# Constant products on TensorE on both sides of the variance in three layer norms of a decoder trunk

## The chip, the cores and the metric

The kernel runs on one core of a Trainium2 chip. The metric is the device time of one execution in microseconds (us). Five engines work beside each other: TensorE (PE; PEld is its loading of weights), VectorE (DVE), ScalarE (ACT), GpSimd (POOL) and SyncE (SP), which here only issues transfers. TensorE's clock has two levels, 2.4 and 1.2 GHz; the profile shows the granted clock as a share of the higher one (1.00 and 0.50).

## What is computed

Two layers of a hybrid decoder trunk over 304 tokens (272 of a prompt, 8 times 4 samples) at a width of 1024. Layer 0 has retention and mLSTM heads, then a SwiGLU; layer 1 has gated DeltaNet and GLA heads, then a mixture of 8 experts of which each token takes 2. After each half layer comes a norm over the width:

```python
def _layer_norm(x, g, b):
    mu = x.mean(-1, keepdims=True)
    var = jnp.square(x - mu).mean(-1, keepdims=True)
    return (x - mu) * lax.rsqrt(var + LN_EPS) * g + b
...
x = _layer_norm(ALPHA * x + h, p['ln0_mix_g'], p['ln0_mix_b'])   # n0m_
x = _layer_norm(ALPHA * x + f, p['ln0_ffn_g'], p['ln0_ffn_b'])   # n0f_
x = _layer_norm(ALPHA * x + h, p['ln1_mix_g'], p['ln1_mix_b'])   # n1m_
```

The fourth norm is made on token rows by other code and is not touched.

## The kernel before

Activations lie with the width on the partitions: `zT` and `xT` are 8 slices of 128 x 304, and a sum over the width is a product with a constant matrix whose entries are 1/1024 (`meanD`, a part of the table `cc`, as is the identity `ident`). Weight products are made three times on split operands (`mm3`: high times high, lines L612 to L614); a plain product of f32 operands is one call in the code and two records in the trace. Each engine has its own instruction list in the order of the code, and the engines meet at semaphores; PE's order is written out by hand.

Each of the three norms goes through the engines in turn:

- PE, `ln_sum` (L731): the means, 8 calls, most of them between other work, into one bank of PSUM.
- DVE (L2164): takes the mean off, in four chunks of two slices. ACT (L1470): squares each chunk into `mix` and signals `sq`.
- PE, `ln_var` (L739): 8 calls over the squares; it waits for a chunk before each pair.
- ACT (L1472, L1473): logarithm and exponential, each with a load of its table, give the reciprocal deviation.
- DVE (L2169, L2176) scales `zT`, in two halves of four slices, then applies gain and bias to `xT`; ACT (L1479) and DVE (L1898) make the split copies `x_out` or `x_in`.

What PE does next differs. After `n0m_` it is the first hidden block of the SwiGLU (L612, from `x_out`). After `n0f_` it is `narrow(1)` (L606), a product of 8 calls with a narrow matrix, four per half of `xT`, and then the first of the projections (`unit1(0)`, L612). After `n1m_` it is the router (L1209, L1211): per half of `xT`, for three groups of tokens (128, 128 and 48), four calls whose moving operand is 8 columns wide, then transposes of `xT` to token rows (L592). The router's logits go to a long chain on DVE that picks experts, a gather of tokens, and the expert products (L1271 to L1276), whose weights `u_raw` SP loads as earlier ones are used up. While `n1m_` runs, ACT and DVE also split the first two weight tiles of the experts (L1656, L2509).

Of the kernel before, what the change touches and what calls it, by code (L numbers as in the profile page):

```python
# [85 lines left out]
def build(nc, I, O):  # L86
# [63 lines left out]
    def s(name):  # L150

        kind = WHERE.get(name, (name, 0))[0]
        if kind not in sems:
            sems[kind] = ctx.enter_context(nc.semaphore(kind))
        return sems[kind]

    def at(name, n):

        return s(name), n + WHERE.get(name, (name, 0))[1]

    with ctx:
# [3 lines left out]
        def sb(name, shape):  # L165

            n = 8 * -(-math.prod(shape[1:]) // 8)
            t = nc.alloc_sbuf_tensor_at(name, shape, F32, offset=SBUF0 + 4 * words[0])
            words[0] += n
            return t  # L170
# [10 lines left out]
        cc = sb("cc", [128, 512])  # L181
# [23 lines left out]
        PS = ctx.enter_context(nc.psum_tensor("PS", [128, 8, 512], F32))  # L205

        def const(table, name):
            a, n = table[name]
            return (cc if table is CC else cst)[:, a:a + n]

        ident, meanD, meanE, ones = (const(CC, n) for n in ("ident", "meanD", "meanE", "ones"))
# [376 lines left out]
        def _(pe):  # L588
            mm = PEE.matmul
# [134 lines left out]

            def ln_sum(p, ks, ready, count):

                for k in ks:
                    pe.wait_ge(*at(ready, count - KT + k + 1))  # L730
                    last = mm(PS[:, LNB[p], 0:T], meanD, zT[:, k, :], start=k == 0, stop=k == KT - 1)  # L731
                if KT - 1 in ks:
                    last.then_inc(s(p + "mean"), 1)

            def ln_var(p):
                for k in range(KT):
                    if k % 2 == 0:
                        pe.wait_ge(*at(p + "sq", k // 2 + 1))
                    last = mm(PS[:, LNB[p] + 1, 0:T], meanD, mix[:, k, :], start=k == 0, stop=k == KT - 1)  # L739
                last.then_inc(s(p + "var"), 1)  # L740

            def mean_between(p, count):

                return lambda t: ln_sum(p, {1: range(4), 3: range(4, 6)}.get(t, ()), "b_ev", count)

            def ffn():
# [4 lines left out]
                def half(e, is_last):  # L751
                    for j in range(FT):
                        pe.wait_ge(*at("f0_lo", e * UN + (UC + j + 1)))
                        pe.wait_ge(*at("f0_hid_ev", e * FT + max(j, 1)))
                        for gu in range(2):
                            for k in range(KT):
                                if (j, gu, k) == (0, 0, 4):
                                    pe.wait_ge(*at("xlo", 6))
                                w = [gu_parts(j, part)[:, gu, k, :] for part in range(2)]
                                last = mm3(PS[:, 2 * (j % 2) + gu, 0:T], w, [x[0][:, k, :], x[1][:, k, :]], k == 0, k == KT - 1)  # L760
                        last.then_inc(s("f0_hid_pe"), 1)
                    for d in range(KT):
                        pe.wait_ge(*at("f0_lo", e * UN + (UC + FT + d + 1)))
                        pe.wait_ge(*at("f0_down_ev", e * KT + d + 1))
                        for j in range(FT):
                            if d == 0 and j >= FT - 2:
                                pe.wait_ge(*at("f0_hid_ev", e * FT + j + 2))
                            w = [down_parts(d, part)[:, j, :] for part in range(2)]
                            last = mm3(PS[:, 4 + d % 4, 0:T], w, [hsplit[0][:, j, :], hsplit[1][:, j, :]], j == 0, j == FT - 1)
                        last.then_inc(s("f0_down_pe"), 1)  # L770
                        if is_last and d >= 2:
                            ln_sum("n0f_", [d - 2], "f0_down_ev", 4 + FE * KT)

                over_halves(half)
                ln_sum("n0f_", [6, 7], "f0_down_ev", 4 + FE * KT)
                ln_var("n0f_")

            def rotate(half):
# [189 lines left out]
            for n in range(36, 40):  # L968
                out_unit(n, lambda d: OBANK[d], lambda d: OFREE[d])
                if n == 38:  # L970
                    ln_sum("n0m_", range(2), "a_ev", 40)
            ln_sum("n0m_", range(2, KT), "a_ev", 40)
            ln_var("n0m_")
            pe.wait_ge(*at("xlo", 5))
            ffn()
# [111 lines left out]
            for i, (a, n) in enumerate(TILES):  # L1087
# [18 lines left out]
                if i < 2:  # L1106
                    for h in range(H):
                        last = mm(PS[:, 5, 128 * h:128 * h + 128], ktg[:, i, 128 * h:128 * h + 128], rhsk[:, i, 128 * h:128 * h + 128],
                                  start=True, stop=True)
                    last.then_inc(s("g_spe"), 1)  # L1110
            pe.wait_ge(*at("g_wev", 3))
            for b, h in enumerate(range(H)):
# [5 lines left out]
                for b_ in range(NB):  # L1118
                    last = mm(PS[:, b, TP + 4 * b_:TP + 4 * b_ + 4], stA[:, 4 * b_ + h, :], qe[:, h, TP + 4 * b_:TP + 4 * b_ + 4],
                              start=False, stop=b_ == NB - 1)  # L1120
                last.then_inc(s("g_o"), 1)
            for h in range(H):
# [8 lines left out]
                for j, b in enumerate(GPAIRS[h]):  # L1131
                    last = mm(PS[:, b, :], ktg[0:R2, 2, kc], ub[h % 2][0:R2, 1 + 4 * j:5 + 4 * j, :].rearrange("p a b -> p (a b)"),
                              start=True, stop=True)
# [37 lines left out]
            for h in range(H):  # L1171
# [3 lines left out]
                for i in (2, 0, 1):  # L1175
                    a, n = TILES[i]
                    mm(PS[:, h, a:a + n], vtl[0:n, i, 128 * h:128 * h + 128], attl[0:n, h, a:a + n], start=i == 2, stop=False)
                for c in range(1, 5):
                    n = 64 if c < 4 else PR2
                    mm(PS[:, h, 64 * c:64 * c + n], sc[:, c - 1, p, :], q2[:, h, 64 * c:64 * c + n], start=False, stop=False)  # L1180
                for b in range(NB):
                    last = mm(PS[:, h, TP + 4 * b:TP + 4 * b + 4], stG[:, 2 * b + p, :], q2[:, h, TP + 4 * b:TP + 4 * b + 4],
                              start=False, stop=b == NB - 1)
# [15 lines left out]
            group(1, xsplit["out"], lambda t: [at("l_stu", 4)], between=mean_between("n1m_", 4 * GEND))  # L1199
            ln_sum("n1m_", [6, 7], "b_ev", 4 * GEND)  # L1200
            ln_var("n1m_")


# [1601 lines left out]
```

## Time and profile before

| | us |
|---|---|
| median of 3 runs (1542.83 to 1544.66) | 1544.57 |
| profiled execution, its own time | 1545.56 |
| its span in the trace | 1543.7 |
| PE busy | 1423.6 (92%) |
| DVE busy | 977.1 (63%) |
| ACT busy | 744.3 (48%) |
| mean granted clock of PE | 0.922 |

Busy time of PE is not PE at its peak: records of neighbouring products overlap, and at the lower clock the same product is busy for longer. The span is the profiled execution from its first to its last instruction; about 1.9 us of the execution's time lie around it.

### The profile page before, as it was taken

The page shows a single profiled execution, that of the slowest core. Times are in us where ns is not written, and L with a number is a line of the kernel's source. Part 1 is how long each engine was busy: PE and PEld are TensorE (multiplying, and loading weights), DVE is VectorE, ACT ScalarE, POOL GpSimd, SP SyncE. Part 2 cuts the span into 40 slices and gives each one's busy share as a digit, 9 for nine tenths or more (in the row PEclk, how much of TensorE's full clock was granted, in tenths as well). Part 3 has the DMA queues.
Part 4 walks back from the last instruction along what each step waited for, and adds up shares of the span by engine and source line. Part 5 has one row for each costly group of instructions (what it writes and reads, how often), then busy time and mean ns, then how long its engine had stood idle before and what let it go on. Part 6 is the DMA issues. An engine that isn't in the chain of part 4 may idle for free.

```text
span 1543.7 us, 18458 instructions
## 1 busy us (share of the span) xinstructions
PE 1423.6 (92%) x7933; PEld 1240.2 (80%) x7933; DVE 977.1 (63%) x939; ACT 744.3 (48%) x622; POOL 231.3 (15%) x166
## 2 busy tenths in 40 slices
PE   7999999799999789998989767999999999999994
PEld 6898886799999578996676666788888888888883
DVE  4533366554553657742535556688988889888886
ACT  4434322432332674321313325577766777677771
POOL 0110303000000000001222030000000002366562
PEclk9999997899999988998556958999999999999998
DMA  6422634645424122211132528799999996400002
GB/s 242 155 96 82 230 96 129 210 123 184 147 83 144 45 69 69 87 55 55 26 118 79 199 87 313 275 377 372 374 391 379 374 372 236 164 28 14 15 14 97
DMA packets 80891, 254.81 MB, mean 165 GB/s; under 512 B 11569, under 2 KB 47701, under 8 KB 68009
## 3 DMA queue, kind: packets, MB, share of 16 engines
q1 hardware_dynamic: 66008, 224.53, 40.3%
q0 software_dynamic: 14800, 29.10, 6.1%
q8 instruction: 63, 1.03, 0.3%
q14 instruction: 20, 0.16, 0.0%
HBM read 306.09 MB, written 16.70 MB: 209 GB/s over the span
## 4 chain that ended last, share of the span: by engine, by line
PE 79%; DVE 7%; DMA 6%; ACT 5%; issue 3%; POOL 0%; POOLq 0%; SPq 0%; DVEq 0%; ACTq 0%
PE PS L612 11%; PE PS L614 10%; PE PS L613 10%; PE PS L1271 7%; PE PS L1273 7%; PE PS L1276 7%; DMA u_raw<-in_w_moe 4%; PE PS L592 3%; PE PS L1294 2%; PE PS L1298 2%; PE PS L1295 2%; PE PS L1008 2%; ACT u_hi L1656 1%; PE PS L677 1%; PE PS L739 1%
## 5 line engine op out<-in xcount | busy, mean ns | idle before, releaser
L2509 DVE TENSOR_TENSOR u_lo<-u_raw,u_hi 128x2816 fp32r<-128x2816 f32 x144 | 442.1, 3089 | 106.2 <-ACT u_hi L1656 105.8
L1656 ACT ACTIVATE u_hi<-u_raw 128x2816 fp32r<-128x2816 f32 x144 | 367.5, 2561 | 181.7 <-DMA u_raw<-in_w_moe 115.5
L612 PE MATMUL PS<-x_in_hi,p_hi 128*128 128x304 f32 x480 | 159.9, 333 | 10.6 <-DVE x_in_lo L1898 10.6
L613 PE MATMUL PS<-x_in_lo,p_hi 128*128 128x304 f32 x480 | 149.6, 312 | 0.0
L614 PE MATMUL PS<-x_in_hi,p_lo 128*128 128x304 f32 x480 | 149.6, 312 | 0.0
L1271 PE MATMUL PS<-u_hi,xg_hi 128*128 128x512 f32 x576 | 142.5, 380 | 5.6 <-DVE xg_lo L2588 3.2
L1273 PE MATMUL PS<-u_hi,xg_lo 128*128 128x512 f32 x576 | 141.3, 377 | 0.0
L1276 PE MATMUL PS<-u_lo,xg_hi 128*128 128x512 f32 x576 | 140.1, 375 | 0.0
L612 PE MATMUL PS<-x_out_hi,w_parts 128*128 128x304 f32 x416 | 128.2, 308 | 8.5 <-DVE x_out_lo L1898 8.5
L614 PE MATMUL PS<-x_out_hi,w_parts 128*128 128x304 f32 x416 | 127.3, 306 | 0.0
L613 PE MATMUL PS<-x_out_lo,w_parts 128*128 128x304 f32 x416 | 126.8, 305 | 0.0
L1271 PEld LDWEIGHTS PS<-u_hi,xg_hi 128*128 128x128 f32 x576 | 103.4, 191 | 28.2 <-DVE xg_lo L2588 3.9
L1844 POOL DMA_INDIRECT u_raw<-in_w_moe,wpick x48 | 109.6, 2283 | 102.4 <-PE PS L1276 72.2
L1913 DVE TENSOR_TENSOR p_lo<-p_raw,p_hi 128x1024 fp32r<-128x1024 f32 x40 | 50.1, 1257 | 118.1 <-ACT p_hi L1358 118.1
L1273 PEld LDWEIGHTS PS<-u_hi,xg_lo 128*128 128x128 f32 x576 | 102.4, 190 | 21.5
L1276 PEld LDWEIGHTS PS<-u_lo,xg_hi 128*128 128x128 f32 x576 | 101.4, 188 | 21.0
L612 PEld LDWEIGHTS PS<-x_in_hi,p_hi 128*128 128x128 f32 x480 | 95.5, 199 | 18.4 <-DVE x_in_lo L1898 10.6
L1294 PE MATMUL PS<-u_hi,ht_hi 128*128 128x512 f32 (+1 forms) x288 | 107.4, 377 | 1.2 <-issue 1.2
L1295 PE MATMUL PS<-u_hi,ht_lo 128*128 128x512 f32 (+1 forms) x288 | 106.3, 373 | 0.0
L613 PEld LDWEIGHTS PS<-x_in_lo,p_hi 128*128 128x128 f32 x480 | 95.8, 200 | 0.4
L614 PEld LDWEIGHTS PS<-x_in_hi,p_lo 128*128 128x128 f32 x480 | 95.0, 198 | 0.0
L2184 DVE TENSOR_TENSOR w_parts<-wring,w_parts 128x2048 fp32r<-128x2048 f32 x20 | 45.8, 2291 | 67.8 <-ACT w_parts L1490 67.8
(545 smaller groups left out, 2527.5 us busy)
## 6 DMA issues: line engine op xcount, KB each, us to landing
u_raw<-in_w_moe SPq DMA_DIRECT2D x96, 1408.0 KB, 8.5
p_raw<-in_w_first SPq DMA_DIRECT2D x40, 512.0 KB, 3.5
p_raw<-in_w_second SPq DMA_DIRECT2D x28, 512.0 KB, 3.5
dring<-in_ffn_w_down SPq DMA_DIRECT2D x8, 1408.0 KB, 7.1
wring<-in_ffn_w_gate SPq DMA_DIRECT2D x9, 1024.0 KB, 5.5
wring<-in_ffn_w_up SPq DMA_DIRECT2D x9, 1024.0 KB, 8.5
wring<-in_w_out SPq DMA_DIRECT2D x2, 2048.0 KB, 7.7
o_rows<-zT POOLq DMA_DIRECT2D x6, 512.0 KB, 6.0
```

The costliest lines, as they stand in the source:

```text
L612: mm(out, w[0], x[0], start=start, stop=False)
L613: mm(out, w[0], x[1], start=False, stop=False)
L614: return mm(out, w[1], x[0], start=False, stop=stop)
L1271: mm(PSf[:, a:a + w], x_hi, w_hi[:, a:a + w], start=k == 0, stop=False)
L1273: mm(PSf[:, a:a + w], x_lo, w_hi[:, a:a + w], start=False, stop=False)
L1276: last = mm(PSf[:, a:a + w], x_hi, w_lo[:, a:a + w], start=False, stop=k == GUK - 1)
L1294: mm(o, h[0][:, j, :], w_hi[:, a:a + w], start=j == 0, stop=False)
L1295: mm(o, h[1][:, j, :], w_hi[:, a:a + w], start=False, stop=False)
L1656: A(uhi[n % HIS][:], uraw[n % RAW][:], COPY).then_inc(s("u_hi"), 1)
L1844: pool.indirect_dma_start(uraw[n % RAW][:], None, w_rows, bass.IndirectOffsetOnAxis(ap=wpick[:, o, u:u + 1], axis=0), bounds_check=NE * UP ...
L1913: TT(plo[n % PRAW][:], praw[n % PRAW][:], phi[n % PHI][:].bitcast(F32), SUB).then_inc(s("a_lo"), 1)
L2509: TT(ulo[n % RAW][:], uraw[n % RAW][:], uhi[n % HIS][:].bitcast(F32), SUB).then_inc(s("u_lo"), 1)
```

## The change

Three calls that multiply the identity by the whole table `cc` (128 x 512 f32) are put ahead of the variance, behind the last mean, and six behind it. They write PSUM bank 7, which nobody reads before it is written anew. They wait for nothing and signal nothing. All three norms call `ln_var`.

```diff
+            def warm(n):
+
+                for _ in range(n):
+                    mm(PS[:, 7, :], ident, cc[:], start=True, stop=True)
+
...
             def ln_var(p):
+                warm(3)
                 for k in range(KT):
                     if k % 2 == 0:
                         pe.wait_ge(*at(p + "sq", k // 2 + 1))
                     last = mm(PS[:, LNB[p] + 1, 0:T], meanD, mix[:, k, :], start=k == 0, stop=k == KT - 1)
                 last.then_inc(s(p + "var"), 1)
+                warm(6)
```

PE's list at the first norm, before: the last projection (L613, L614), the means, the variance, then the first hidden block.

```order
L613 MATMUL PS<-x_out_lo,p_hi_82 128x304
L614 MATMUL PS<-x_out_hi,p_lo_81 128x304
L731 MATMUL PS<-zT,cc 128x304 x6
L739 MATMUL PS<-mix,cc 128x304 x8
L612 MATMUL PS<-x_out_hi,w_parts 128x304
```

The same place with the change (its lines from 726 on are numbered 5 to 7 higher):

```order
L613 MATMUL PS<-x_out_lo,p_hi_82 128x304
L614 MATMUL PS<-x_out_hi,p_lo_81 128x304
L736 MATMUL PS<-zT,cc 128x304 x6
L730 MATMUL PS<-cc 128x512 x3
L745 MATMUL PS<-mix,cc 128x304 x8
L730 MATMUL PS<-cc 128x512 x6
L612 MATMUL PS<-x_out_hi,w_parts 128x304
```

Nothing else moved: L730 stands once between the means and the variance and once between the variance and the next real work.

At the third norm PE's list before runs from the last product of the mixer's output to the router:

```order
L614 MATMUL PS<-x_out_hi,w_parts 128x304
L731 MATMUL PS<-zT,cc 128x304 x4
L739 MATMUL PS<-mix,cc 128x304 x8
L1209 MATMUL PS<-proj,xT 128x8 x8
L1209 MATMUL PS<-proj,xT 48x8 x4
L1209 MATMUL PS<-proj,xT 128x8 x4
```

And with the change:

```order
L614 MATMUL PS<-x_out_hi,w_parts 128x304
L736 MATMUL PS<-zT,cc 128x304 x4
L730 MATMUL PS<-cc 128x512 x3
L745 MATMUL PS<-mix,cc 128x304 x8
L730 MATMUL PS<-cc 128x512 x6
L1216 MATMUL PS<-proj,xT 128x8 x8
L1216 MATMUL PS<-proj,xT 48x8 x4
L1216 MATMUL PS<-proj,xT 128x8 x4
```

Here too the constants stand between the variance and what waits for the normalized `xT`. The other engines' lists are unchanged.

## Rows read from the trace of the kernel before

**Rows 1.** The chain that ended last: shares of the span by engine

```profile
PE 79%; DVE 7%; DMA 6%; ACT 5%; issue 3%; POOL 0%; POOLq 0%; SPq 0%; DVEq 0%; ACTq 0%
```

**Rows 2.** Timeline at `n0m_`: start, duration (us), engine, line, count [idle before, releaser]

```profile
263.73 3.23 PE L731 MATMUL PS<-zT,cc 128*128 128x304 f32 x12
268.58 4.36 PE L739 MATMUL PS<-mix,cc 128*128 128x304 f32 x16 [1.62 <-ACT mix L1470]
281.30 0.59 PE L612 MATMUL PS<-x_out_hi,w_parts 128*128 128x304 f32 x1 [8.35 <-DVE x_out_lo L1898]
```

**Rows 3.** Stretches at `n0m_`: length, busy of PE, PEld, DVE, ACT, POOL, clock, DMA

```profile
275.00:276.00 1.00, 0.00 (x0) 0.00 (x0) 0.80 (x1) 0.17 (x1) 0.00 (x0) 0.92 1.08 346
286.00:287.00 1.00, 1.00 (x8) 1.00 (x8) 0.00 (x0) 0.00 (x0) 0.00 (x0) 0.96 1.09 346
```

**Rows 4.** Timeline at `n0f_`

```profile
507.03 1.70 PE L731 MATMUL PS<-zT,cc 128*128 128x304 f32 x6
510.35 4.36 PE L739 MATMUL PS<-mix,cc 128*128 128x304 f32 x16 [1.62 <-ACT mix L1470]
520.06 6.74 PE L606 MATMUL PS<-xT,proj 128*80 128x304 f32 x16 [5.35 <-DVE xT L2176]
522.50 1.47 DVE L2176 TENSOR_SCALAR xT<-zT,vec 128x304 f32<-128x304 f32 x4
526.41 0.53 PE L612 MATMUL PS<-x_in_hi,p_hi 128*128 128x304 f32 x1
```

**Rows 5.** Stretches at `n0f_`

```profile
518.00:519.00 1.00, 0.00 (x0) 0.00 (x0) 0.96 (x3) 0.57 (x2) 0.00 (x0) 0.59 0.00 0
525.00:526.00 1.00, 1.00 (x5) 0.58 (x4) 1.00 (x3) 0.76 (x1) 0.00 (x0) 0.99 0.00 0
```

**Rows 6.** Timeline at `n1m_`

```profile
869.66 1.44 PE L731 MATMUL PS<-zT,cc 128*128 128x304 f32 x5
873.93 6.08 DVE L2509 TENSOR_TENSOR u_lo<-u_raw,u_hi 128x2816 fp32r<-128x2816 f32 x2
874.73 6.95 PE L739 MATMUL PS<-mix,cc 128*128 128x304 f32 x16 [3.63 <-ACT mix L1470]
887.03 6.10 PE L1209 MATMUL PS<-proj,xT 128*128 128x8 f32 x32 [5.35 <-DVE xT L2176]
888.25 1.48 DVE L2176 TENSOR_SCALAR xT<-zT,vec 128x304 f32<-128x304 f32 x4
```

**Rows 7.** Stretches at `n1m_` and over the router

```profile
873.00:874.00 1.00, 0.00 (x0) 0.00 (x0) 1.00 (x3) 1.00 (x2) 0.00 (x0) 0.58 0.00 0
880.00:881.00 1.00, 1.00 (x5) 0.75 (x4) 0.02 (x1) 0.00 (x0) 0.00 (x0) 1.00 0.00 0
886.00:887.00 1.00, 0.00 (x0) 0.00 (x0) 1.00 (x4) 0.00 (x0) 0.00 (x0) 0.91 0.00 0
889.00:900.00 11.00, 11.00 (x61) 10.80 (x61) 3.20 (x19) 1.25 (x2) 0.00 (x0) 0.50 0.00 0
```

**Rows 8.** The chain over the router and behind it: start, us, what

```profile
893.65 1.80 PE PS L1209 x8
895.98 0.74 PE PS L1209 x8
896.97 4.49 PE PS L592 x24
...
920.42 2.69 PE PS L1271 x6
...
945.47 9.28 DMA u_raw<-in_w_moe
```

**Rows 9.** Timeline of PE: 128 x 512 products of f32

```profile
1518.24 5.55 PE L1323 MATMUL PS<-mix,arena 128*128 128x512 f32 x12 [0.69 <-ACT mix L1683]
```

**Rows 10.** PEld: weight loads of 128 x 128 for one-column products

```profile
222.75 0.52 PEld L957 LDWEIGHTS PS<-arena 128*128 128x128 f32 x4
```

**Rows 11.** The stretch around rows 10

```profile
222.00:224.00 2.00, 2.00 (x16) 1.93 (x16) 1.11 (x1) 0.80 (x1) 0.00 (x0) 1.00 1.09 373
```


## The prediction

> **What bounds the kernel now.** I read the chain that ended last first: PE holds 79% of it [rows 1], so what PE does or waits for in a norm is paid in full unless something says otherwise. Then I read the timeline around each norm, then the granted clock there in stretches of 1 us, then the chain again between the router and the experts. In each norm PE stands idle twice: while DVE and ACT make the squares, and while ACT and DVE turn the variance into a normalized `xT`.
>
> - `n0m_`: idle 1.62 us before the variance and 8.35 us after it [rows 2]. The clock is full through the first; it falls in the second at about 275.84 (0.92 of that microsecond's mean is 0.84 us at full and the rest at half), 2.9 us after the last variance record ended at 272.94. It is full again at about 286.1 [rows 3]. So 281.3 to 286.1, 4.8 us of the hidden block, run at 1.2 GHz.
> - `n0f_`: idle 1.62 and 5.35 us [rows 4]. The clock falls at about 518.2, 3.5 us after 514.71, and is back at 525.0 [rows 5]: 4.95 us of `narrow(1)` at half rate.
> - `n1m_`: idle 3.63 us before the variance [rows 6]. The clock falls at 873.2, 2.1 us after the means ended at 871.10, and is back at 880.0 [rows 7]; the variance takes 6.95 us where the other two take 4.36. After it idle 5.35 us; the clock falls again at 886.8, and this time stays at 0.50 for the whole router [rows 7], though PE is busy all through.
>
> **The price of the constants.** None of their shape is in the trace with these operands. The variance's 16 records take 4.36 us, the last of them 0.42 of it, so one follows the other after 3.94/15, nearly 0.26 us with 0.1 lost at the start: 0.256 us for 304 columns at full clock (the L731 rows give the same). Scaled to 512 columns that is 0.431 us. The nearest row of that width, the closing product L1323, gives at most (5.55 - 0.59)/11 = 0.451 us with small waits in it [rows 9]. I take 0.431. `warm(3)` is 6 records, 2.59 us; `warm(6)` is 12, 5.17 us. With 0.451 they would be 2.71 and 5.41.
>
> The Trainium skill, page "TensorE: Matmul & The Clock Gate", section "Back-to-back issue gap", gives N/2.4 + 2.5 ns for a product of N columns at full clock, 216 ns at 512. By it the estimate for `warm(3)` would be 1.3 us, which fits into the 1.62 us wait, and 2.6 us for `warm(6)`. The L739 rows disagree: 304 columns of f32 take 256 ns a record there, where the rule gives 129. The row decides.
>
> **`warm(3)`.** At `n0m_` the means end at 266.96 [rows 2]. Then come 2.59 of constants and 16 x 0.256 = 4.10 of variance, which ends at 273.65 and not at 272.94: +0.71 us. The squares don't hide this, since after its first chunk the variance ran without a pause (16 records in 4.36 us), that is, on PE's own pace. ACT's logarithm waits behind the variance, so the whole tail of the norm moves by 0.71. `n0f_` has the same figures (508.73 + 2.59 + 4.10 = 515.42 against 514.71): +0.71. At `n1m_` the constants end at 871.10 + 2.59 = 873.69, before the squares come at 874.73, so they cost nothing there; they leave 1.0 us idle in place of 3.6, and the clock held through 1.62 us elsewhere. The variance then takes 4.36 in place of 6.95: -2.59 us. DVE, whose splits of expert weights run until 880.01 [rows 6], is needed again at 883.94 - 2.59 or so, and is free by then.
>
> **`warm(6)`.** It ends 5.17 us behind the variance.
>
> - `n0m_`: 273.65 + 5.17 = 278.82. The hidden block can start at 281.30 + 0.71 = 282.01, so 3.2 us stay idle. Three of the four falls in these norms came 2.1, 2.9 and 3.5 us after the last wide product, the fourth at 5.2; so the clock probably falls here too, only later. Bounds: it doesn't fall, and all 4.8 us of half rate go (2.4 us saved), or it falls and stays low as long as before (0 saved). I take 3 chances in 4 of a fall, which leaves 3.6 us low and saves 0.6. With the 0.71, this norm is +0.1.
> - `n0f_`: 515.42 + 5.17 = 520.59, against a start of `narrow(1)` at 520.06 + 0.71 = 520.77. The clock stays up. But `narrow(1)` can't use it: its first four calls end at 520.77 + 8 x 0.256 = 522.8, and the second half of `xT` comes at 523.97 + 0.71 + 0.1 = 524.8 [rows 4]. Eight records from there end the issue at 526.85, where `unit1(0)` began at 526.41 before: +0.4 us. Between +0.2 and +0.7.
> - `n1m_`: variance ends at 881.68 - 2.59 = 879.09, constants at 884.26, router from 887.03 - 2.59 = 884.44, at full clock. A router call is bound by its weight load. Before, at 0.50, eight records of 128-wide weights took 1.80 us and eight of 48 took 0.74 [rows 8], so the first half of the router took 2 x 1.80 + 0.74 = 4.34, and the second, from there to 896.97, 5.60. At full clock [rows 11] four such loads take 0.52 us [rows 10], 0.13 each: the first half is 16 x 0.13 + 8 x 0.07 = 2.65 us. It ends at 887.1, and the second half of `xT` comes at 889.73 - 2.59 = 887.14. The eight-column products did not bring the clock back in 9.4 us of steady work before, so I count them as idling for the clock: it falls 2.1 to 5.2 us behind the constants, between 886.4 and 889.5. So the first half runs mostly at full clock, and the second about as before. It ends at 887.2 + 5.6 = 892.8 in place of 896.97: -4.1 us for this norm, variance included. Bounds: -2.6 if the clock falls as the router starts, and -5.5 if it lasts 2 us into the second half, each microsecond of which saves about 0.7.
>
> On this point the Trainium skill, same page, section "What's actually happening", says that "the default state is throttled, and activity releases the throttle". Taken with busy time as activity, the router would lift the clock by itself; the 0.50 through 889 to 900 disagrees [rows 7], and wide constants are then the kind of work that holds it.
>
> **Is it paid out?** The first two shifts lie on PE's chain. The third goes through the logits to the expert products at 920.42. Their weights are a limit later (a wait of 9.28 us for `u_raw` at 945.47 [rows 8]), but those loads are issued as PE frees buffers, so they move with it.
>
> **The sum.** +0.1 + 0.4 - 4.1 = -3.6 us. The profiled execution took 1545.56, so 1541.96 by it; it lies 1.0 above the median of the runs, from which I forecast 1544.57 - 3.6 = 1541.0.
>
> **The rivals.**
>
> - *The router stays slow* (chance 0.27). The clock falls as the router begins or within its first tenths, since its eight columns give PE little to do and the constants ended just before. For it: they never lifted the clock. Against it: the shortest time to a fall was 2.1 us. It leaves 0.1 + 0.4 - 2.6 = -2.1 us, 1542.5, no change that can be told.
> - *The gain of the third norm is not paid out* (0.04). The expert weights' loads would have to be paced by something that doesn't move. Against it: SP issues them on PE's signals. +0.5 us, 1545.1.
> - *The constants take half of what the rows give* (0.03). No row speaks for it. Then there is no delay in the first two norms, but after the variance only 2.6 us are covered, and 5.8, 2.8 and 2.8 us stay idle. The clock falls mostly as before; only the third variance gains: -2.6 us, 1542.0. The Trainium skill's rule quoted above would have it so.
> - *Slower: the constants themselves run at half clock* (0.06). If the clock is low when `warm(6)` begins, 12 records take 10.3 us against waits of 8.35, 5.35 and 5.35: +2.0, +5.0, +5.0, and with the 0.71 twice and the third variance slow as before +13, 1558. It decides from a clock that is low for more than the first microsecond or so of `warm(6)` in the two tight places, where only 0.2 us are spare. Against it: in all three norms the variance itself would run at full clock up to then. A milder form: the records take 0.451, and `warm(6)` ends some 0.05 late, +0.1 in all.
> - The likeliest, as summed: 0.60. Its own range is 1539.3 to 1542.3: the three places differ among themselves by 1.4 us in how soon the clock falls, and each of the terms can be off by about 1.
>
> **How the numbers follow.** A measurement of this kernel can tell about 0.2%, 3.1 us, from no change. The sum lies only 0.5 us beyond this. Of the 0.60, three quarters lie below 1541.5 (0.46), and chance variants with no fall at `n0m_` under the first rival add 0.05: faster 0.51. Slower has the 0.06 of half-clock constants less its mild form, 0.05. The rest, 0.44, is no change. The range for 8 in 10 takes the likeliest down to 1539.0 and the first two rivals up to 1543.8.
>
> **What would show it.** In the profile after: L730 with 18 records per norm, about 0.43 us apart; L745 in three groups of about 4.3 us each, the third at 1.00; the first two groups with no idle time before them and ending 6.7 us behind the means; clock 1.00 at `narrow(1)`, and its second half waiting for `xT`; the router's first half in 2.7 us; from the end of the third norm's means to the first transposes 21.8 us in place of 25.9. Wrong would be: a clock that falls during constants, constants that end behind the data they wait beside, or a router at 0.50 from its first record.

## The result, and the profile after

The changed kernel is faster. Its median is 1537.12 us over 20 runs (1529.34 to 1545.54), that of the kernel before 1542.44 us over 20 (1536.83 to 1548.85); the ratio is 0.9966 with an interval of 0.9952 to 0.9981, that is, 2.9 to 7.4 us less. I forecast 1541.0 in a range of 1539.0 to 1543.8, so the time lies below the range, while the difference forecast, -3.6 us, lies inside the measured interval. The profiled execution took 1538.24 us with a span of 1536.4. One execution of all in this document, of the whole change run again, took 2625.38 us where its 11 others took 1532 to 1546; it counts as slow, and every ratio is of fast executions alone.

The chain that ended last, by engine, for [rows 1]:

```profile
PE 81%; DVE 7%; DMA 4%; ACT 4%; issue 2%; POOL 0%; POOLq 0%; SPq 0%; DVEq 0%; ACTq 0%
```

The timeline after, at `n0m_`, for [rows 2]: start, duration, engine, line, count. L736 is the means, L730 the constants, L745 the variance, L1523 the first SiLU of the hidden block.

```profile
257.68 2.72 PE L736 MATMUL PS<-zT,cc 128*128 128x304 f32 x10
260.24 2.74 PE L730 MATMUL PS<-cc 128*128 128x512 f32 x6
262.82 4.26 PE L745 MATMUL PS<-mix,cc 128*128 128x304 f32 x16
266.91 5.31 PE L730 MATMUL PS<-cc 128*128 128x512 f32 x12
275.39 0.59 PE L612 MATMUL PS<-x_out_hi,w_parts 128*128 128x304 f32 x1 [3.17 <-DVE x_out_lo L1905]
287.09 0.42 ACT L1523 ACTIVATE proj<-PS 128x304 f32<-128x304 f32 x1
```

The variance ends at 267.08, 6.68 us behind the means' end at 260.40 (5.98 before), and the constants behind it leave 3.17 us idle. The clock there, for [rows 3] (the column behind POOL's):

```profile
272.00:275.00 3.00, 0.22 (x1) 0.00 (x0) 3.00 (x4) 2.39 (x5) 0.00 (x0) 1.00 1.08 346
275.00:276.00 1.00, 0.61 (x2) 0.64 (x3) 1.00 (x4) 0.88 (x2) 0.00 (x0) 0.60 1.11 352
276.00:278.00 2.00, 2.00 (x9) 2.00 (x9) 1.76 (x2) 1.63 (x1) 0.00 (x0) 0.50 1.10 347
278.00:279.00 1.00, 1.00 (x7) 1.00 (x6) 0.00 (x0) 0.61 (x1) 0.00 (x0) 0.69 1.10 350
```

It fell 3.0 us behind the constants' end at 272.22 and was back after 3.4 us. The hidden block's first SiLU before, to measure the norm by what PE has done and not by when it starts:

```profile
293.70 0.42 ACT L1516 ACTIVATE proj<-PS 128x304 f32<-128x304 f32 x1
```

From the means' end to it: 26.7 us before (293.70 - 266.96), 26.7 after (287.09 - 260.40). What the constants ahead cost and what those behind gave back about cancel.

At `n0f_`, for [rows 4] and [rows 5]:

```profile
500.42 1.70 PE L736 MATMUL PS<-zT,cc 128*128 128x304 f32 x6
508.62 5.31 PE L730 MATMUL PS<-cc 128*128 128x512 f32 x12
514.13 2.25 PE L606 MATMUL PS<-xT,proj 128*80 128x304 f32 x8 [0.20 <-DVE xT L2183]
518.10 2.27 PE L606 MATMUL PS<-xT,proj 128*80 128x304 f32 x8 [1.72 <-DVE xT L2183]
519.98 0.53 PE L612 MATMUL PS<-x_in_hi,p_hi 128*128 128x304 f32 x1
...
505.00:530.00 25.00, 23.08 (x114) 16.96 (x113) 18.07 (x30) 17.51 (x28) 0.66 (x4) 1.00 0.14 42
```

`narrow(1)` runs at full clock and waits 1.72 us for the second half of `xT`. From the means' end to the first projection 17.9 us, before 17.7.

At `n1m_`, for [rows 6] to [rows 8]:

```profile
867.47 2.21 PE L736 MATMUL PS<-zT,cc 128*128 128x304 f32 x8
873.31 4.36 PE L745 MATMUL PS<-mix,cc 128*128 128x304 f32 x16 [1.06 <-ACT mix L1477]
877.51 5.31 PE L730 MATMUL PS<-cc 128*128 128x512 f32 x12
883.03 2.38 PE L1216 MATMUL PS<-proj,xT 128*128 128x8 f32 x24 [0.20 <-DVE xT L2183]
885.78 1.53 PE L1216 MATMUL PS<-proj,xT 128*128 128x8 f32 x8 [0.38 <-DVE xT L2183]
891.08 5.38 PE L592 MATMUL PS<-cc,xT 128*128 128x128 f32 x24
915.46 2.69 PE L1278 MATMUL PS<-u_hi,xg_hi 128*128 128x512 f32 x6 [2.42 <-issue]
...
868.00:886.00 18.00, 16.36 (x67) 9.82 (x66) 14.81 (x19) 10.51 (x10) 0.00 (x0) 1.00 0.06 27
886.00:887.00 1.00, 1.00 (x8) 1.00 (x7) 0.00 (x0) 0.00 (x0) 0.00 (x0) 0.60 0.00 0
887.00:896.00 9.00, 9.00 (x47) 8.50 (x48) 3.88 (x21) 2.45 (x4) 0.00 (x0) 0.50 0.12 50
```

The clock is full from the means through the variance (4.36 us where it took 6.95) and the router's first half (2.38 us), and falls at about 886.2 in the second. From the means' end at 869.68 to the transposes 21.4 us, before 25.8.

The third norm's gain is paid out as far as the expert weights. The first wait for them on the chain, which ended at 954.75 us before (945.47 + 9.28 [rows 8]), is here:

```profile
940.91 7.85 DMA u_raw<-in_w_moe
```

It ends at 948.76. Counted from the end of the third norm's means, the weights are there after 79.1 us, before after 83.7.

The three norms together give -4.3 us (-0.05 + 0.18 - 4.40), and the two profiled spans differ by 7.3. The other 3.0 us are a balance of stretches in which no instruction had moved. Up to the end of the first norm's means the changed kernel's execution is 6.6 us shorter (260.40 against 266.96), between the second norm and the end of the third one's means it is 5.0 us longer (869.68 - 519.98 against 871.10 - 526.41), from the transposes to the first expert product 0.9 longer, and behind that 2.3 shorter. So a difference of two spans says little about a change of this size. Row of the stretch up to 255 us, before and then after:

```profile
0.00:255.00 255.00, 239.78 (x1425) 207.94 (x1426) 117.96 (x160) 92.18 (x130) 37.60 (x26) 0.94 0.44 143
```

```profile
0.00:255.00 255.00, 241.40 (x1467) 209.63 (x1468) 125.70 (x180) 94.82 (x132) 41.66 (x33) 0.96 0.44 145
```

The same instructions got a mean clock of 0.94 in one execution and 0.96 in the other.

### The profile page after: what moved, and what is told of

The parts are those of the page before. It is cut to its first block, busy times and chain, and to the rows that moved or that the text cites. A ratio compares the mean times of both kernels' runs of the same rounds, so it can differ in the third digit from the quotient of the medians.

```text
span 1536.4 us, 18566 instructions
## 1 busy us (share of the span) xinstructions
PE 1444.2 (94%) x7987; PEld 1247.5 (81%) x7987; DVE 979.7 (64%) x939; ACT 745.2 (49%) x622; POOL 244.8 (16%) x166
## 4 chain that ended last, share of the span: by engine, by line
PE 81%; DVE 7%; DMA 4%; ACT 4%; issue 2%; POOL 0%; POOLq 0%; SPq 0%; DVEq 0%; ACTq 0%
PE PS L612 11%; PE PS L614 10%; PE PS L613 10%; PE PS L1278 7%; PE PS L1280 7%; PE PS L1283 7%; DMA u_raw<-in_w_moe 3%; PE PS L592 3%; PE PS L1301 3%; PE PS L1305 3%; PE PS L1302 3%; PE PS L1015 2%; ACT u_hi L1663 1%; PE PS L677 1%; PE PS L1189 1%
## 5 line engine op out<-in xcount | busy, mean ns | idle before, releaser
L613 PE MATMUL PS<-x_in_lo,p_hi 128*128 128x304 f32 x480 | 148.4, 309 | 0.0
L614 PE MATMUL PS<-x_in_hi,p_lo 128*128 128x304 f32 x480 | 148.4, 309 | 0.0
L1851 POOL DMA_INDIRECT u_raw<-in_w_moe,wpick x48 | 121.5, 2531 | 94.6 <-PE PS L1283 69.0
L614 PE MATMUL PS<-x_out_hi,w_parts 128*128 128x304 f32 x416 | 127.3, 306 | 0.0
L613 PE MATMUL PS<-x_out_lo,w_parts 128*128 128x304 f32 x416 | 126.7, 305 | 0.0
L612 PEld LDWEIGHTS PS<-x_in_hi,p_hi 128*128 128x128 f32 x480 | 94.2, 196 | 17.7 <-DVE x_in_lo L1905 10.5
L613 PEld LDWEIGHTS PS<-x_in_lo,p_hi 128*128 128x128 f32 x480 | 94.5, 197 | 0.4
L614 PEld LDWEIGHTS PS<-x_in_hi,p_lo 128*128 128x128 f32 x480 | 93.9, 196 | 0.0
```

Of the source, the lines that this page charges most:

```text
L612: mm(out, w[0], x[0], start=start, stop=False)
L613: mm(out, w[0], x[1], start=False, stop=False)
L614: return mm(out, w[1], x[0], start=False, stop=stop)
L1851: pool.indirect_dma_start(uraw[n % RAW][:], None, w_rows, bass.IndirectOffsetOnAxis(ap=wpick[:, o, u:u + 1], axis=0), bounds_check=NE * UP ...
```

## The experiments

**Theory A**: the change acts at its three places and nowhere else, most of it at the third norm; the difference between spans and the scatter of the runs come from clock falls elsewhere, which differ from execution to execution. **Theory B**: the change gives more than the rows at the norms show, or the first two norms give part of it. Four kernels split the change; each calls `warm` with a number for each norm.

**Third norm alone.**

```diff
-                warm(3)
+                warm({"n0m_": 0, "n0f_": 0, "n1m_": 3}[p])
...
-                warm(6)
+                warm({"n0m_": 0, "n0f_": 0, "n1m_": 6}[p])
```

> Constants around the third variance alone (three ahead, six behind). Theory A, the change pays at the third norm and hardly elsewhere: from the end of that norm's means to the first transposes 21.4 us as with the whole change (25.8 before), the first two norms as before (26.7 us from the end of the means to the first SiLU, 17.7 to the first projection), and the time 4.1 to 4.4 us under the kernel before. Theory B, the first two norms give part of the measured 5.3 us: only about 2.5 to 3.5 us under it.

Ratio 0.9976 (0.9955 to 0.9998): 0.3 to 6.9 us faster, 3.7 in the middle, medians 1540.05 and 1543.17. That interval holds both theories' numbers. The third norm took 21.4 us, as expected. The first two, which here are as before, took 26.1 and 17.3 us and not 26.7 and 17.7: by so much a norm differs from one execution to the next with nothing changed in it.

**First two norms alone.**

```diff
-                warm(3)
+                warm({"n0m_": 3, "n0f_": 3, "n1m_": 0}[p])
...
-                warm(6)
+                warm({"n0m_": 6, "n0f_": 6, "n1m_": 0}[p])
```

> Constants around the first two variances alone. Theory A: from the means' end 26.7 and 17.9 us, the third norm 25.8 us with its variance near 7 us, and the time within 1 us of the kernel before (+0.2 by the traces, +0.5 as I forecast). Theory B: 1.5 to 2.5 us faster.

Ratio 0.9998 (0.9974 to 1.0021): no change that can be told, between 4.0 us less and 3.2 more. 26.8, 17.9 and 26.2 us at the three norms. Its third variance and router stand as before:

```profile
870.41 7.36 PE L745 MATMUL PS<-mix,cc 128*128 128x304 f32 x16 [3.63 <-ACT mix L1477]
883.12 6.10 PE L1216 MATMUL PS<-proj,xT 128*128 128x8 f32 x32 [5.35 <-DVE xT L2183]
```

The times of these two kernels leave both theories open. Their rows put the gain that can be seen at the third norm.

**Only the constants ahead.**

```diff
                 last.then_inc(s(p + "var"), 1)
-                warm(6)
+                warm({"n0m_": 0, "n0f_": 0, "n1m_": 0}[p])
```

> Three constants ahead of each variance, none behind. Theory A: the first two variances end 0.71 us later, nothing given back there (+1.4 us); the third variance at full clock takes 4.36 us (-2.6), the router starts at half clock again: -1.2 us in all. Rival, that the clock is held into the router by the warm variance alone: -2.6 us and a router half at full clock.

Ratio 0.9983 (0.9962 to 1.0004), -2.6 us with an interval that takes in both theories' numbers, so the rows decide: 28.0 and 18.4 us at the first two norms, the worst of all kernels, and 23.2 at the third, 2.6 less than before, which is the variance at full clock and nothing more. The clock held for 4.9 us behind the variance's end at 871.76 and fell at about 876.7, just before the router began, so the rival did not come about, if narrowly:

```profile
867.40 4.36 PE L745 MATMUL PS<-mix,cc 128*128 128x304 f32 x16 [1.06 <-ACT mix L1477]
877.11 6.10 PE L1216 MATMUL PS<-proj,xT 128*128 128x8 f32 x32 [5.35 <-DVE xT L2183]
...
872.00:876.00 4.00, 0.00 (x0) 0.00 (x0) 2.63 (x4) 1.96 (x3) 0.00 (x0) 1.00 0.00 0
876.00:878.00 2.00, 0.89 (x5) 0.92 (x5) 2.00 (x4) 0.00 (x0) 0.00 (x0) 0.67 0.00 0
```

**Only the constants behind.**

```diff
             def ln_var(p):
-                warm(3)
+                warm({"n0m_": 0, "n0f_": 0, "n1m_": 0}[p])
```

> Six constants behind each variance, none ahead. Theory A: the first two variances end 4.36 us after their start as before; the first norm gains 0.5 us or so, the second 0.3; at the third the variance still takes about 7 us and the router's first half runs at full clock (-1.5 us): -2.3 us in all. Rival, that the gain of the third norm comes from behind the variance alone: -4 us.

Ratio 0.9976 (0.9957 to 0.9995), -3.7 us, with an interval (0.8 to 6.6 us less) that holds the expected 2.3 and the rival's 4; 26.0 and 17.2 us, the third norm 24.0. Its rows there are the two parts side by side: the variance slow, the router's first half fast.

```profile
872.90 7.34 PE L745 MATMUL PS<-mix,cc 128*128 128x304 f32 x16 [3.63 <-ACT mix L1477]
885.59 2.38 PE L1216 MATMUL PS<-proj,xT 128*128 128x8 f32 x24 [0.20 <-DVE xT L2183]
```

The two halves of the change give 2.6 and 1.8 us there against 25.8, and together 4.4.

**Trimmed to where it pays.**

```diff
-                warm(3)
+                warm({"n0m_": 0, "n0f_": 0, "n1m_": 3}[p])
...
-                warm(6)
+                warm({"n0m_": 8, "n0f_": 6, "n1m_": 6}[p])
```

> Constants only where the traces so far show a gain: none ahead of the first two variances and three ahead of the third; behind them eight, six and six. At the first norm 8 x 0.86 = 6.9 us of the 8.35 us wait are covered, so I expect full clock for the hidden block: 25.0 us from the end of the means to the first SiLU (26.1 to 26.7 without constants); at the second 17.2; at the third 21.4 to the transposes. In all about 6 us under the kernel before. Rival: the clock falls in the first norm all the same; then as with three and six, 26 us there.

Ratio 0.9963 (0.9939 to 0.9988), -5.7 us; 25.4 (25.0 expected), 17.2 and 21.4 us. With eight calls behind the first variance the clock held into the hidden block:

```profile
267.93 7.03 PE L730 MATMUL PS<-cc 128*128 128x512 f32 x16
...
268.00:278.00 10.00, 8.54 (x28) 4.39 (x27) 9.01 (x13) 7.25 (x12) 0.00 (x0) 1.00 1.09 348
```

**Narrow constants.** The same waits filled with calls whose moving operand is 8 columns wide.

```diff
                 for _ in range(n):
-                    mm(PS[:, 7, :], ident, cc[:], start=True, stop=True)
+                    for _ in range(3):
+                        mm(PS[:, 7, 0:8], ident, cc[:, 0:8], start=True, stop=True)
```

> The same busy time made of constants 8 columns wide: nine calls ahead, eighteen behind, by 0.26 us. Theory A, it is wide products that hold the clock, not a busy engine: the clock falls among them as it fell in the idle time, the third variance takes about 7 us, the router runs at half clock, and the eighteen calls take up to 8.1 us and end behind the data in the second and third norm; the time is no better than before, up to 5 us slower. Rival, busy is enough: as the change itself, 21.4 us at the third norm.

Ratio 0.9996 (0.9974 to 1.0019): the gain is gone. 26.2, 17.4 and 26.0 us. At the third norm:

```profile
872.64 2.07 PE L731 MATMUL PS<-cc 128*128 128x8 f32 x18
876.44 7.35 PE L746 MATMUL PS<-mix,cc 128*128 128x304 f32 x16 [1.72 <-ACT mix L1478]
883.63 4.08 PE L731 MATMUL PS<-cc 128*128 128x8 f32 x36
889.14 5.91 PE L1217 MATMUL PS<-proj,xT 128*128 128x8 f32 x32 [1.43 <-DVE xT L2184]
...
875.00:877.00 2.00, 0.56 (x1) 0.50 (x2) 2.00 (x3) 2.00 (x4) 0.00 (x0) 0.67 0.00 0
887.00:899.00 12.00, 10.57 (x62) 10.31 (x62) 4.85 (x12) 0.00 (x0) 0.00 (x0) 0.60 0.00 0
```

Ahead of the variance PE was busy for 2.07 us of the wait; the clock fell at about 875.7, 2.9 us behind the means and 1.0 us behind the last of the narrow constants. Behind the variance, which ended at 883.79, it fell at about 889.4 (0.60 over 12 us is 2.4 us at full), 5.6 us later, about as soon as it did with nothing there (5.2). My fear that the eighteen calls would end late wasn't borne out: they ran at full clock, 0.11 us a record, and left 1.43 us.

In both of these waits PE also stood idle for a while before the clock fell. The second norm parts the two, as its narrow constants fill the wait behind the variance but for 0.37 us:

```profile
510.34 4.34 PE L746 MATMUL PS<-mix,cc 128*128 128x304 f32 x16
514.51 5.14 PE L731 MATMUL PS<-cc 128*128 128x8 f32 x36
520.03 6.31 PE L606 MATMUL PS<-xT,proj 128*80 128x304 f32 x16 [0.37 <-DVE xT L2184]
...
517.00:518.00 1.00, 1.00 (x8) 1.00 (x8) 1.00 (x1) 0.00 (x0) 0.00 (x0) 0.65 0.00 0
```

The variance ended at 514.68 and the clock fell at about 517.3, 2.6 us later, while PE had been busy without a pause. In the trace of the change, with wide constants in the same wait (508.62 to 513.93 there), it stood at 1.00 from 505 to 530.

**More waits of the same kind.** The trimmed version, with constants in four further waits between the router and the first expert product. The second argument is the PSUM bank.

```diff
+            warm(5)
             pe.wait_ge(*at("x_hot", 1))
...
+            warm(2)
             pe.wait_ge(*at("x_tok", 4))
             turn_spread()
+            warm(3, 5)
             turn_tokens(0)
+            warm(2, 5)
             pe.wait_ge(*at("x_last", 1))
```

> The trimmed version with more constants (five, two, three and two calls) in the four waits of PE between the router and the first expert product. If the clock there is the same matter as in the norms: from the first transposes to the first expert product 3 us less than the 23.5 to 24.6 of the other kernels, or the first block of expert products at full clock; 8 to 10 us under the kernel before in all. Rival: the constants start at half clock there, last twice as long and end behind the data: no gain, or a loss of up to 4 us.

Ratio 0.9922 (0.9896 to 0.9949): 8 to 16 us faster, the best of all, with a median of 1528.14 over 9 runs against 1541.93. From the first transposes to the first expert product 22.3 us, where the trimmed version took 24.4; that is 1.2 to 2.3 us less than the other kernels and not the 3 expected. The other sign expected came: the first block of expert products ran at full clock.

```profile
911.34 1.51 PE L1279 MATMUL PS<-u_hi,xg_hi 128*128 128x512 f32 x6 [0.75 <-issue]
915.24 1.44 PE L1279 MATMUL PS<-u_hi,xg_hi 128*128 128x512 f32 x6
...
897.00:911.00 14.00, 12.56 (x44) 6.02 (x42) 13.38 (x38) 4.34 (x4) 7.39 (x4) 1.00 0.28 80
```

The block takes 3.9 us (915.24 - 911.34) where the changed kernel needs 6.1 (from 915.46, shown above, to this row):

```profile
921.58 1.44 PE L1278 MATMUL PS<-u_hi,xg_hi 128*128 128x512 f32 x6
```

That is 2.1 + 2.2 = 4.3 us beyond the trimmed version, and 9 us or so against the kernel before, inside the interval. It is paid out too: the wait for the expert weights ends at 942.48, 74.8 us behind the third norm's means, where the trimmed version took 79.7 and the kernel before 83.7.

```profile
934.58 7.90 DMA u_raw<-in_w_moe
```

**The whole change again.**

> The whole change a second time, for another profile and more runs. If the difference to the kernel before is what the three norms give in the traces, 26.7, 17.9 and 21.4 us again, and a median 3.5 to 4.5 us under the kernel before. Rival, the 5.3 us measured first are the change's own, with a gain outside the norms: 5 us or more again.

Ratio 0.9973 (0.9951 to 0.9995), -4.2 us; 26.8, 17.9 and 21.7 us.

All ten profiles, in us, each number the difference of two rows (the end of the means as the start of L731 or L736 and its duration): at the first norm to the first SiLU, at the second to the first projection, at the third to the transposes, and from these to the first expert product. "To weights" is the stretch from the end of the third norm's means to the end of the first wait for `u_raw` on the chain. The last columns are the moment at which the first norm's means end, up to which all ten kernels are the same, and the mean clock up to 255 us.

| kernel | 1st | 2nd | 3rd | to experts | to weights | means end | clock |
|---|---|---|---|---|---|---|---|
| before | 26.7 | 17.7 | 25.8 | 23.5 | 83.7 | 266.96 | 0.94 |
| the change | 26.7 | 17.9 | 21.4 | 24.4 | 79.1 | 260.40 | 0.96 |
| the change again | 26.8 | 17.9 | 21.7 | 23.9 | 78.7 | 264.43 | 0.95 |
| third norm alone | 26.1 | 17.3 | 21.4 | 24.4 | 79.6 | 262.08 | 0.95 |
| first two alone | 26.8 | 17.9 | 26.2 | 23.7 | 84.2 | 260.00 | 0.97 |
| only ahead | 28.0 | 18.4 | 23.2 | 24.6 | 82.1 | 258.29 | 0.97 |
| only behind | 26.0 | 17.2 | 24.0 | 23.5 | 80.4 | 264.07 | 0.95 |
| trimmed | 25.4 | 17.2 | 21.4 | 24.4 | 79.7 | 262.10 | 0.95 |
| narrow | 26.2 | 17.4 | 26.0 | 23.8 | 83.3 | 267.39 | 0.93 |
| more waits | 25.3 | 17.2 | 21.4 | 22.3 | 74.8 | 264.88 | 0.94 |

Each row is one execution. "To weights" separates the kernels by what stands at the third norm: 83.3 to 84.2 us with no wide constants there, 82.1 with them only ahead, 80.4 only behind, 78.7 to 79.7 with both, and 74.8 with the further waits filled too.

## Why the prediction was right or wrong

**The step that failed is the last one**, "from which I forecast 1544.57 - 3.6 = 1541.0", and the range around it. The median of three runs that I set out from lies 2.1 us above that of 20 runs of the same kernel (1542.44; later sets of 35 and 32 gave 1543.17 and 1541.93). I took 1542.83 to 1544.66 for the kernel's scatter; over 20 runs it is 1536.83 to 1548.85. The range had no term for how far the median of three such executions can lie from the kernel's own. From the median of 20 the same sum gives 1538.8, and the same range, moved down by 2.1 us, 1536.9 to 1541.7; the measured 1537.12 lies in it, near its lower end. The other 1.7 us are the difference, -5.3 measured against -3.6 forecast, which its interval (2.9 to 7.4 us less) does not tell apart. It took both to leave the range: 1544.57 - 5.3 = 1539.3 lies in it as well.

Two things point to the clock as the source of the scatter. In the table the untouched stretch up to the first norm ends between 258.3 and 267.4 us, 9.1 us apart, and it ends later the lower its mean clock was. And over the 32 runs of the kernel before in the second set, time and mean granted clock go together with a correlation of -0.87, 11 us for 0.01 of clock; over the 35 runs of the first set it is -0.71 and 8 us, over the 20 runs of the change -0.85 and 7 us. What sets the clock apart from one execution to the next is not shown. I had seen the unevenness in the norms ("the three places differ among themselves by 1.4 us in how soon the clock falls") and had counted it for three places, not for all the others that one execution passes.

**The sum, term by term.**

- *The price of the constants*: 12 records in 5.31 us, the last 0.6 of it, is 0.43 us a record; forecast 0.431. Right, and the price of half as much is refuted.
- *`warm(3)` delays the first two variances by 0.71 us*: the variance ends 6.68 us behind the means, forecast 6.69. Right. The experiment with constants only ahead shows it unpaid: 28.0 and 18.4 us.
- *First norm +0.1*: 0.0 and +0.1 in the two profiles of the change against the one before. Against the execution that left this norm alone and took 26.1 it would be +0.6 and +0.7, so +0.1 and a small loss cannot be told apart. The clock fell in the 3.2 us that stay idle, and stayed low for 3.4 us (forecast 3.6). Trimmed, the norm comes to 25.4.
- *Second norm +0.4*: +0.2. Full clock at `narrow(1)`, and its wait for the second half of `xT`, as forecast.
- *Third norm -4.1* (the working, 892.8 against 896.97, gives -4.2): -4.4 and -4.1. The variance gives 2.6, the router the rest; its first half took 2.38 us, forecast 2.65. The clock fell 3.4 us behind the last constant (882.82), within the forecast 2.1 to 5.2, though PE stood idle for only some 0.6 us of that.
- *"They move with it"*, of the expert weights' loads: they did. The wait for them ends 4.6 and 5.0 us earlier behind the third norm's means (79.1 and 78.7 us against 83.7).
- *A term put at nothing*: the way from the transposes to the first expert product is 0.9 and 0.4 us longer in the two profiles of the change, and this was not in the sum. The 24 transposes took 5.38 and 4.87 us where they took 4.56 before; 5.38 is the length with all but the end of them at 0.50. All four kernels with 5.38 have constants on both sides of the third variance, and so has the one with 4.87; the other five took 4.2 to 4.9. So this may well be a cost of the change, which brings the transposes forward into the time at half clock. That cause is not shown.

Up to the first expert product the parts come to -3.4 us in each profile of the change against the profile before, forecast -3.6; up to the weights to -4.4 and -4.7. Measured were -5.3 (2.9 to 7.4) and -4.2 (0.8 to 7.6). Both measurements fit these parts. That the change gives more than they show is possible by the intervals and is not shown.

**The rivals.** The router did not stay slow. The gain was paid out, as the wait for the weights shows. The constants did not run at half clock at the three norms: in each their 12 records took 5.31 us. Of the two rules of the Trainium skill, page "TensorE: Matmul & The Clock Gate", that of "Back-to-back issue gap" does not hold for these f32 products (216 ns by it, 0.43 us in the rows). That of "What's actually happening", that activity releases the throttle, does not hold here with busy time taken as activity: at the second norm the narrow constants kept PE busy without a pause and the clock fell at 517.3; with the wide ones it held.

## What to carry to other kernels

Constant products in a wait of TensorE pay where the work behind the wait is at half clock, on the chain, and able to start at once; they cost in full where they stand ahead of work that runs at TensorE's own pace. Size them from the trace to end just before the data comes, make them wide (512 columns held the clock here, 8 gave nothing, and no width between was tried), and measure the wait by what is done some way behind it. Before writing down a range, take the scatter of single executions, and distrust the spread of three.

## What the runs showed of the hardware

- Busy time alone did not hold TensorE's clock: with products 8 columns wide it fell 2.6 us behind the last wide one with PE busy throughout (second norm), and 2.9 and 5.6 us behind it at the third, where with nothing there it fell after 2.1 and 5.2. In an earlier stretch of the kernel before, where products of 48 rows and up to 512 columns (L677) alternate with others of 128 rows and 128 columns (L674), the clock fell at about 234.9 with PE busy, and stood at 0.50 from then to 240 with PE busy throughout:

```profile
233.66 2.41 PE L677 MATMUL PS<-dring,arena 48*128 48x512 f32 x4
236.00 1.22 PE L674 MATMUL PS<-arena 128*128 128x128 f32 x4
...
234.00:235.00 1.00, 1.00 (x3) 0.37 (x2) 1.00 (x2) 0.00 (x0) 0.70 (x1) 0.94 0.00 0
236.00:240.00 4.00, 4.00 (x10) 2.51 (x10) 3.98 (x5) 0.54 (x1) 3.16 (x2) 0.50 0.03 9
```

- The same program on one core scatters by 12 to 17 us of 1540 (sets of 20, 35 and 32 runs of the kernel before, 20 of the change), with its mean granted clock between 0.921 and 0.937 over the 20 runs of the change.
